# Sparse attention with scores and logits four items ahead, four probability buffers, and two page slots

## The diff under test

The scores and logits run four items ahead in place of three, with four probability buffers in place of three. The strips (bias rows, reversed) of the next pair are made by GpSimd at tile 2 in place of tile 7, and the window strip keeps only its masked 128 columns: the other 512 columns of a window item are read from the main strip, so the pieces of a long window item are 128 and 512 wide in place of 512 and 128. The two page slots and the condition that frees them stay.

```diff
-    NBUF = 3
+    NBUF, AHEAD = 4, 4
...
+        if br == SLIDE and n > WIN:
+            return [n - WIN, WIN]
...
+    begin = lambda u, i: sum(widths(u)[0:i])
...
-        wstrip, cstrip = sb("wstrip", [P, 2, 2, WSTRIPW]), sb("cstrip", [P, 2, 2, CSTRIPW])
+        wstrip, cstrip = sb("wstrip", [P, 2, 2, P]), sb("cstrip", [P, 2, 2, CSTRIPW])
...
-                nc.gpsimd.tensor_copy(wstrip[:, p % 2, :, P:WSTRIPW], backwards(strip(p)[:, :, 0:WIN]))
-                nc.gpsimd.tensor_tensor(wstrip[:, p % 2, :, 0:P], backwards(strip(p)[:, :, WIN:WSTRIPW]),
+                nc.gpsimd.tensor_tensor(wstrip[:, p % 2, :, :], backwards(strip(p)[:, :, WIN:WIN + P]),
                                         K["wmask"].unsqueeze(1).to_broadcast([P, 2, P]), ALU.add).then_inc(S["wstrip_ready"], 1)
...
-                if br == SEL and t == NTILE - 1 and p + 1 < NPAIR:
+                if br == SEL and t == 2 and p + 1 < NPAIR:
                     other_strips(p + 1)
...
-            for n in range(-3, U):
-                if n + 3 < U:
-                    scores(n + 3)
+            for n in range(-AHEAD, U):
+                if n + AHEAD < U:
+                    scores(n + AHEAD)
...
-                        if br == SEL or t < WIN // P:
-                            end = (t + 1) * P - 512 * i
+                        a = begin(u, i)
+                        if br == SLIDE and t >= WIN // P and i == 0:
+                            plus = wstrip[:, p % 2, g, :]
+                        else:
+                            end = keys(u)[1] - a
                             plus = backwards(strip(p)[:, g, end - w:end])
...
-            for n in range(-3, U + 1):
+            for n in range(-AHEAD, U + 1):
                 if n >= 1:
                     store(n - 1)
-                if n + 3 < U:
-                    logits(n + 3)
+                if n + AHEAD < U:
+                    logits(n + AHEAD)
```

More of the change, by code:

```diff
@@ L1046 @@
 NCMP = TP // CB
-STRIPW, CSTRIPW, WSTRIPW = TP, NCMP + 4 * (NTILE - 1), WIN + P
+STRIPW, CSTRIPW = TP, NCMP + 4 * (NTILE - 1)
 def first_layer(nc, w1, psum, bank, at, width, kv, rows):
@@ L1832, in scores @@
                             else:
-                                k0 = keys(u)[0] * P + 512 * i
+                                k0 = keys(u)[0] * P + begin(u, i)
                                 src = zn[:, (Q_KSEL if br == SEL else Q_KWIN) - 4, :]
@@ L2109, in logits @@
                     for g in range(2):
-                        if br == SEL or t < WIN // P:
-                            end = (t + 1) * P - 512 * i
+                        a = begin(u, i)
[3 more added lines that the diff above has]
+                            end = keys(u)[1] - a
                             plus = backwards(strip(p)[:, g, end - w:end])
-                        else:
-                            plus = wstrip[:, p % 2, g, 512 * i:512 * i + w]
-                        ins = negated(pb[:, b, g, 512 * i:512 * i + w], psum[:, 2 * (n % 2) + g, 0:w], plus,
+                        ins = negated(pb[:, b, g, a:a + w], psum[:, 2 * (n % 2) + g, 0:w], plus,
                                       nm[:, b, g, 0:1] if i else -NEG, nm[:, b, g, i:i + 1])
@@ L2240, in _ @@
             last_chunk = [at[PAGES, s, LASTC] for s in range(2)]
-            for n in range(-3, U + 1):
+            for n in range(-AHEAD, U + 1):
                 if n >= 1:
                     store(n - 1)
-                if n + 3 < U:
-                    logits(n + 3)
+                if n + AHEAD < U:
+                    logits(n + AHEAD)
                 if 0 <= n + 2 < U:
                     factors(n + 2)
-                if n + 4 == at[OWN_BIAS, 0, 0]:
+                if n + AHEAD + 1 == at[OWN_BIAS, 0, 0]:
                     spread_buckets()
```

## What the kernel has to compute

```python
def masked_softmax(s, mask):
    p = jax.nn.softmax(jnp.where(mask, s, -1e30), axis=-1)
    return jnp.where(mask, p, 0.0)
# three branches, each with its own keys and values, and a T5 distance bias on every logit
o_cmp = masked_softmax(q @ kcmp.T * scale + bias, dist >= 0) @ vcmp           # 32-token blocks
o_sel = masked_softmax(q @ k_sel.T * scale + bias, (d >= 0)) @ v_sel          # 16 chosen blocks of 64
o_win = masked_softmax(q @ k_win.T * scale + bias, (d >= 0) & (d < 512)) @ v_win
o = g[..., 0] * o_cmp + g[..., 1] * o_sel + g[..., 2] * o_win                 # gates
```

## Where the time went without the edit

| what | value |
|---|---|
| measured time | 2271.54 us |
| profiled execution | 2278.08 us, span 2276.1 us |
| TensorE busy, whole span | 2167.6 us (95%) |
| VectorE, ScalarE, GpSimd busy | 1286.7, 846.6, 621.8 us |
| stretch 482 to 820 us (the sparse stage) | TensorE 299.13 of 338.00 us, VectorE 227.87, ScalarE 201.28, GpSimd 75.13 |
| granted clock of TensorE in that stretch | 0.95 |
| page transfers, 128 KB each | 3.6 us (SyncE) and 4.2 us (GpSimd) from issue to landing |

### Its profile

How to read it: one execution, slowest core, us unless ns; L and a number is a source line. 1 busy time by engine, 2 the same in 40 slices (tenths; PEclk the granted TensorE clock), 3 DMA queues, 4 the chain that set the end, 5 groups by cost and what they waited for, 6 DMA issues and landing times. The chain is left out here.

```text
span 2276.1 us, 42843 instructions
## 1 busy us (share of the span) xinstructions
PE 2167.6 (95%) x17101; PEld 1981.1 (87%) x17101; DVE 1286.7 (57%) x2350; ACT 846.6 (37%) x1720; POOL 621.8 (27%) x523
## 2 busy tenths in 40 slices
PE   9999998988988989999999999999899999999997
PEld 6799977866555579999999988899899999999997
DVE  5214253356675671132337154567899887876957
ACT  5222253136655650011243133553333433334443
POOL 5000035402222211122011300241344433445643
PEclk9999998889999999999999999998999999999998
DMA  4321197963443431111310155232223232265234
GB/s 144 108 65 47 21 225 229 312 235 120 145 146 115 160 107 42 64 53 42 132 42 34 58 228 233 79 131 85 90 104 109 74 120 90 87 234 188 91 121 148
DMA packets 133714, 276.35 MB, mean 121 GB/s; under 512 B 24626, under 2 KB 79571, under 8 KB 128332
## 3 DMA queue, kind: packets, MB, share of 16 engines
q1 hardware_dynamic: 110796, 232.32, 30.6%
q0 software_dynamic: 10368, 28.33, 3.8%
q10 hardware_dynamic: 12352, 12.96, 1.8%
HBM read 229.49 MB, written 48.26 MB: 122 GB/s over the span
## 5 line engine op out<-in xcount | busy, mean ns | idle before, releaser
L88 PE MATMUL psum<-merged_high,oq_half 128*128 128x352 f32 x768 | 189.1, 326 | 1.8 <-POOL oq_half L69 1.4
L88 PE MATMUL psum<-ff_t,ff_x_slots 128*128 128x264 f32 x1200 | 149.1, 284 | 1.4 <-DVE ff_x_slots L69 1.4
L88 PEld LDWEIGHTS psum<-ff_t,ff_x_slots 128*128 128x128 f32 x1200 | 147.1, 188 | 1.7 <-issue 1.6
L88 PEld LDWEIGHTS psum<-merged_high,oq_half 128*128 128x128 f32 x768 | 135.2, 190 | 2.5 <-POOL oq_half L69 1.9
L1698 POOL DMA_DIRECT2D na_kv<-in_pool x128 | 69.2, 541 | 225.2 <-PE psum L1902 156.6
L88 PE MATMUL psum<-x_half_high,mg_w_high 128*128 128x352 f32 x384 | 124.0, 323 | 2.0 <-ACT gated L2383 1.2
L88 PE MATMUL psum<-h_again_low,mg_w_high 128*128 128x352 f32 x384 | 123.1, 321 | 0.0
L88 PE MATMUL psum<-x_half_high,mg_w_low 128*128 128x352 f32 x384 | 123.0, 320 | 0.0
L2000 ACT ACTIVATE na_pt<-psum 128x512 f32<-128x512 f32 (+1 forms) x170 | 86.5, 543 | 90.3 <-PE psum L1875 81.8
L88 PE MATMUL psum<-ff_bslot,ff_x_slots 128*128 128x264 f32 x888 | 117.3, 285 | 0.7 <-DVE ff_z L4348 0.7
L69 POOL TENSOR_TENSOR ff_x_slots<-low,ff_x_slots 128x512 fp32r<-128x512 f32 x52 | 82.2, 1595 | 114.1 <-ACT ff_x_slots L3796 108.8
(11 more groups left out here) (671 smaller groups left out, 5620.8 us busy)
## 6 DMA issues: line engine op xcount, KB each, us to landing
na_kv<-in_pool SPq DMA_DIRECT2D x128, 128.0 KB, 3.6
na_kv<-in_pool POOLq DMA_DIRECT2D x128, 128.0 KB, 4.2
ff_bslot_raw<-mid_ops SPq DMA_DIRECT2D x59, 264.0 KB, 3.1
mid_ops<-ff_bufs SPq DMA_DIRECT2D x11, 1056.0 KB
mg_w<-in_w_merge SPq DMA_DIRECT2D x15, 768.0 KB, 4.4
ring<-in_f_wu SPq DMA_DIRECT2D x11, 1024.0 KB, 5.4
low<-in_f_wg SPq DMA_DIRECT2D x22, 512.0 KB, 4.5
first_pages<-in_pool SPq DMA_DIRECT2D x68, 128.0 KB, 5.7
```

What stands on the lines that cost most here:

```text
L88: ins = nc.tensor.matmul(out, w[a], x[b], start=first and n == 0, stop=last and n == 2)
```

## A guess before measuring

TensorE bounds the sparse-attention stage, busy 299.1 of about 338 us, so at most 38.9 us of idle time can be won. Terms: 2271.5 + 35 + 5 - 13 = 2298 us, predicted as 2297, range 2274 to 2318 us.

## Measured

The edit cost 1.9% of the run time.

The kernel takes 2317.01 us, the median of four runs (2312.19 to 2320.43), against 2270.14 us before (2266.53 to 2273.16, here with a fourth run). The two medians differ by 46.9 us, or 2.1%. The ratio recorded with these runs is 1.0188 with a 95% interval of 1.0166 to 1.0210, which would be 38 to 48 us; so the kernel is slower beyond doubt, but by how much is known only to some 5 us. The profiled executions, 2316.89 and 2278.08 us, have spans of 2314.9 and 2276.1 us, so what the two traces can explain is 38.8 us; that of before was 8 us above its median, and no trace shows why.

The account below looks back on a forecast made before the run.

Parts of the forecast that it names:

- The growth of the page waits: Sparse-attention stage, page scores: ten TensorE waits for page chunks each grow by about 3.5 us, 35 us in all.
- The slower matmuls after a wait: Sparse-attention stage, TensorE: matmuls after page waits run slower, as eight took 1.90 us against 1.06; about 5 us added.
- The credit of 13 us: Sparse-attention stage: 13 of 22.6 us other TensorE idle time won by longer lead, tile 2 strips and shorter strip copy.
- The rival named in the forecast: Sparse-attention stage: waits grow only 1 us each, nearly all 22.6 us goes, about 2260 us; faster by over 0.3%: 0.10.

## Looking back

### Why the prediction was right, and which terms were off

**The cause.** The change made the kernel slower, by 46.9 us between the medians (2270.1 to 2317.0), because the scores of a page chunk (sixteen transfers of the samples' keys and values) moved one item earlier in TensorE's order while the load they need still starts only when the chunk two before it has been used. With everything of the change kept but the lead put back to three items, the kernel took 2266.8 us; with the lead kept at four and a third page slot added, it took 2250.8 us. So neither the lead alone nor the two slots alone cost this time: the pair does. Outside the sparse stage all five profiled kernels spend 1938.8 to 1941.1 us, so the differences lie in the stage.

**The growth of the page waits: right.** It was forecast that ten waits grow by 3.5 us each, since 3.5 us of work leaves the stretch between the release of a slot and the scores, and the load takes as long as ever: 35 us. In one such stretch of each trace the work is 8.0 us before and 4.7 us after, 3.3 us less, and it is 9.8 us from GpSimd's first transfer to the scores against 9.7. In the whole stage TensorE is idle for 50.5 us at the page scores against 16.3, or 34.2 us more; 32.8 of them are waits for pages (16.3 to 49.1 us), still ten in number, and 1.4 one wait for VectorE.

**The slower matmuls after a wait: right in kind, too small.** The forecast added 5 us. TensorE's busy time in the stage grew by 12.5 us (297.6 to 310.1) for the same matmuls: 7.3 us in the page scores (20.3 to 27.6), 9.5 in the page transposes and window values behind them, and 4.3 less in the rest. After a wait of 5.9 us the granted clock was 0.50 for 5.3 us, the 1.2 GHz level, and it hit the page scores and the two groups behind them: 20 value matmuls took 2.40 us where they took 1.31 us at full clock. The forecast read 1.90 us against 1.06 for the eight page-score matmuls behind one wait, 0.84 us more, and put 5 us for all ten; for the page scores alone ten times that would be 8.4 us, and it left out what comes behind them. By the Trainium skill, "TensorE: Matmul & The Clock Gate", section "What's actually happening", the gate sets the clock by how busy TensorE has recently been, and an idle engine falls to half; the rows agree, with 0.50 behind the wait and 1.00 before it. Without page waits (four ahead, three slots) the stage's busy time was 290.6 us at a clock of 0.97.

**The credit of 13 us: too large, and not won by the lead.** The forecast took 13 us off for the longer lead, the earlier strips and the shorter strip copy. All idle time of TensorE other than at the page scores fell only from 21.4 to 13.8 us, by 7.6. With three items ahead and the rest of the change in place it was already 14.0 us, so nothing of it came from the lead; which of the four buffers, the strips and the piece order won it was not measured. With three slots four items ahead took 2250.8 us and three took 2252.4, the idle time of the stage was 16.6 and 16.7 us, and the weight loads of the transposes waited 35.3 and 35.2 us for normalised probabilities. What the lead moves is the scores and logits; the exponentials are still three items ahead and the normalisations two, and it is for these that the transposes wait. That this is why the lead buys nothing is read from the order of the code and these waits; no run moved the exponentials or the normalisations.

**The sum.** From three to four items ahead over two slots, with all else kept, the stage grew from 321.9 to 374.4 us, by 52.5: 36.2 at the page scores (14.3 to 50.5), 16.5 in busy time (293.6 to 310.1), and -0.2 in all other idle time. The rest of the change took the kernel to 0.9966 of its time before (interval 0.9948 to 0.9984), some 8 us less, so the lead over two slots cost some 50 us (2266.8 to 2317.0). The forecast's terms, 35 + 5 - 13, add up to 27 us (2298.5, put as 2297), and the medians differ by 46.9. Of the 20 us between, some 7.5 are the clock and 5.4 the credit, in the traces, less 0.8 for the page waits; the other 8 are that the two profiled executions differ by 38.8 us where the medians differ by 46.9. That part no trace explains, and the measured median lies only 1 us inside the upper end of the forecast range, 2318 us: the direction and the main term were right, the size was short. The rival named in the forecast, waits that grow by only 1 us each while the other idle time vanishes, did not occur in either half: they grew by 3.3 us each, and of 21.4 us of other idle time 13.8 stayed.

### What to carry to other kernels

A longer lead moves not only the consumer's work but also the moment at which its input is needed; where that input comes through a ring of slots, measure the time from the release of a slot until the data can be used (here 10.5 us, from 618.2 to 628.73 us) against the work that lies between the release and the use (here 4.7 us with four items ahead, from 618.2 to 622.86 us, which left 5.87 us of wait). If the ring already shows waits, even of 1.6 us each, lengthen the ring before the lead: with three items ahead a third slot took the 14.3 us of page waits away, and the kernel went from 2266.8 to 2252.4 us. And ask which stage the waiting engine waits for: moving the scores did nothing measurable here for the waits on the normalisation, which stayed where it was.

### What the runs showed of the hardware

A wait of 5.87 us cost more than itself: TensorE came back at a granted clock of 0.50 and needed 5.3 us more to be back near 1.00. Between three and four items ahead over two slots, with all else the same, such waits came with 16.5 us more of busy time beside 36.2 us of idle time. The clock that is shown for the waiting time is still 0.89, so the loss stands in the rows behind the wait, under operations that wait for nothing. Behind each of the ten page waits after the change, 4.30 to 5.87 us long, the eight matmuls of the page scores took 1.70 to 1.94 us. Before it, behind ten waits of 0.56 to 2.87 us, they took 1.06 or 1.07 us eight times, 1.35 us once and 1.90 us once, so the page scores behind a short wait mostly ran at full speed, but not always. The one with 1.90 us was the wait of 2.43 us, and it was followed by 3.7 us at a mean clock of 0.54:

```profile
612.80:615.20 2.40, 0.00 (x0) 0.01 (x1) 2.10 (x8) 1.73 (x4) 0.00 (x0) 1.00 0.31 106
615.20:618.90 3.70, 3.67 (x20) 1.79 (x20) 1.58 (x5) 0.60 (x1) 0.00 (x0) 0.54 0.01 4
```

These two stretches are from the kernel before. GpSimd's eight transfers took 4.69 us to issue in every one of these kernels where nothing came between them. Of the 10.5 us from the release of a slot to the scores, 0.7 pass before GpSimd's first issue, 4.7 in issuing, and 5.1 from there until TensorE starts; SyncE's eight took 4.02 us from 618.42.
